# Layer 1's attention with the exponentials as stationary operand and the values, with a column of ones, as moving operand

### What is the reference?

```python
def sink_attention(qb, k, v, sink, mask):
    s = jnp.einsum('bqhgd,bkhd->bhgqk', qb, k).astype(jnp.float32) * (HEAD_DIM ** -0.5)
    if mask is not None:
        s = jnp.where(mask, s, NEG_INF)
    sk = jnp.broadcast_to(sink.astype(jnp.float32)[None, :, :, None, None], s.shape[:-1] + (1,))
    p = jax.nn.softmax(jnp.concatenate([s, sk], axis=-1), axis=-1)[..., :-1]
    return jnp.einsum('bhgqk,bkhd->bqhgd', p.astype(v.dtype), v)

def mixer_window_gqa(h, p, ctx_kv):
    w_qkv, sink, w_out = p
    proj = h @ w_qkv
    ...
    if ctx_kv is None:
        o = blocked_queries(lambda qb: sink_attention(qb, k, v, sink_g, None), q)
        new_kv = (k, v)
    else:
        q, k = axial_rope(q), axial_rope(k)
        o = windowed_sink_attention(q, k, v, ctx_kv[0], ctx_kv[1], sink_g)
    return o.reshape(B, S, nq) @ w_out, new_kv
```

### What does the change do?

Outputs now have queries on partitions: the exponentials of 128 keys by 128 queries are the stationary tile, and 64 columns of values with a column of ones move, so that the 65th column of a result is the denominator. VectorE adds the sink, inverts and multiplies; TensorE turns the result back by a product with the identity (`turn1`), and VectorE copies it. The heads are put in another order on the host (`H1_HEADS`), so that the two heads of a 128-row chunk use two neighbouring key heads, and keys and values are kept once. One exponential covers both heads of a prompt pair, or all the keys of a sample head, of which only 1,280 of 1,536 score columns are made. One piece `kv1` brings the weights of keys and values.

```diff
-            self.pieces.append((("k1",), [(8, 512, kv * 128 + dup * 64, 64, "w_qkv", 1024 + kv * 64, 64)
-                                          for kv in range(4) for dup in range(2)]))
-            self.pieces.append((("v1",), [(8, 256, 0, 256, "w_qkv", 1280, 256)]))
+            self.pieces.append((("kv1",), [(8, 512, 0, 512, "w_qkv", 1024, 512)]))
...
-        for kv in range(4):
+        for kv in range(2):
             for g in range(2):
...
             elif k == "score1p":
...
+                    for hp, bk in ((0, s.bl), (1, s.bh)):
+                        pr = slice(hp * 64, (hp + 1) * 64)
+                        ins = e.matmul(banks[bk[0]][:, t * 256:(t + 1) * 256], k1_v[pr, s.c // 4, kc:kc + 128], q1_v[pr, s.c, s.s * 256:(s.s + 1) * 256],
+                                       start=True, stop=True)
...
+            elif k == "score1s":
...
+                for kt, q0, n, col in S1_SCORES:
+                    ins = e.matmul(banks[s.bks[col // 512][0]][:, col % 512:col % 512 + n], k1_v[pr, s.c // 4, kt * 128:(kt + 1) * 128],
+                                   q1_v[pr, s.c, q0:q0 + n], start=True, stop=True)
...
+            elif k == "pv1p":
+                bank_free(s.bo)
...
+                e.wait_ge(*V.at(("pp", s.p)))
+                for hp in range(2):
+                    for qt in range(2):
+                        col = (hp * 2 + qt) * 65
+                        for t in range(2):
+                            ins = e.matmul(banks[s.bo[0]][:, col:col + 65], pp_slot(s.p)[:, hp * 512 + t * 256 + qt * 128:hp * 512 + t * 256 + qt * 128 + 128],
+                                           v1_v[:, s.s * 2 + t, s.c // 4 * 2 + hp, :], start=t == 0, stop=t == 1)
...
+            elif k == "pv1s":
...
+                for qt in range(2):
+                    col = (s.hp * 2 + qt) * 65
+                    for i, (kt, pc) in enumerate(S1_KEYS[qt]):
+                        ins = e.matmul(banks[s.bo[0]][:, col:col + 65], ps_slot(s.p)[:, pc:pc + 128], v1_v[:, kt, s.c // 4 * 2 + s.hp, :],
+                                       start=i == 0, stop=i == 4)
...
+            elif k == "turn1":
+                bank_free(s.bk)
+                e.wait_ge(*V.at(("os", s.os[1])))
+                for i in range(2):
+                    for qt in range(2):
+                        ins = e.matmul(banks[s.bk[0]][:, (i * 2 + qt) * 128:(i * 2 + qt + 1) * 128], os_slot(s.os[i])[:, qt, :, :].rearrange("p h e -> p (h e)"), ident_t[:, :],
+                                       start=True, stop=True)
...
-                cs = slice(s.hp * 256, (s.hp + 1) * 256)
...
-                    e.matmul(banks[s.bo[0]][:, cs], v1_v[:, kt, s.c // 2, :, :].rearrange("p d e -> p (d e)"),
-                             p_t[:, p % N_P, half * 256:(half + 1) * 256], start=i == 0, stop=i == n - 1)
-                for i, (kt, p, half) in enumerate(s.kts):
-                    ins = e.matmul(banks[s.bd[0]][:, cs], ones_t[:, :], p_t[:, p % N_P, half * 256:(half + 1) * 256], start=i == 0, stop=i == n - 1)
...
-                    e.activation(out=ta[pr, 0:256], in_=banks[s.bd[0]][pr, h2 * 256:(h2 + 1) * 256], func=AF.Ln, bias=sink_t[pr, s.c:s.c + 1]).then_inc(*act_done.up())
-                free(s.bd)
-                e.wait_ge(act_done.handle, act_done.n)
-                e.activation(out=ta[:, 0:256], in_=ta[:, 0:256], func=AF.Exp, scale=-1.0).then_inc(*act_done.up())
...
+                e.activation(out=pp_slot(s.p).rearrange("p (a b) -> p a b", a=2), in_=ps[:, s.bl[0]:s.bl[0] + 2, :], func=AF.Exp, scale=0.125).then_inc(*act_done.up())
...
+                e.activation(out=ps_slot(s.p), in_=ps[:, :, :].rearrange("p a b -> p (a b)")[:, s.bks[0][0] * 512:s.bks[0][0] * 512 + 1280], func=AF.Exp, scale=0.125).then_inc(*act_done.up())
...
+            elif k == "pv1p" or (k == "pv1s" and s.hp == 1):
+                ob = banks[s.bo[0]][:, 0:260].rearrange("p (i e) -> p i e", e=65)
+                dn = den_t[:, s.dn % N_DN, :]
...
+                e.tensor_tensor(dn, ob[:, :, 64], sink_t[:, s.c * 4:s.c * 4 + 4], ALU.add).then_inc(*dve_done.up())
+                own()
+                e.reciprocal(dn, dn).then_inc(*dve_done.up())
...
+                e.tensor_tensor(os_slot(s.o).rearrange("p q h e -> p h q e"), ob[:, :, 0:64].rearrange("p (h q) e -> p h q e", h=2), by, ALU.mult).then_inc(*dve_done.up())
...
+            elif k == "turn1":
...
+                e.tensor_copy(hT[:, s.c:s.c + 2, s.s * 256:(s.s + 1) * 256], banks[s.bk[0]][:, :].rearrange("p (c t) -> p c t", c=2)).then_inc(*dve_done.up())
```

More of the change, by code:

```diff
@@ L23 @@
 LAM_INIT0 = 0.8 - 0.6 * math.exp(0.0)
-N_TA, N_TD, N_SQ, N_P, N_STG, N_XB, N_RS = 3, 3, 4, 6, 2, 2, 2
+N_TA, N_TD, N_SQ, N_P, N_STG, N_XB, N_RS = 3, 3, 4, 8, 2, 2, 2
+N_PP, N_PS, N_OS, N_DN = 4, 3, 4, 2
 DGRP = ((0, 8), (8, 16), (16, 24), (24, 31))
+H1_HEADS = [4 * (2 * (c // 4) + hp) + c % 4 for c in range(8) for hp in range(2)]
+H1_COLS = np.concatenate([np.arange(h * 64, h * 64 + 64) for h in H1_HEADS])
+S1_SCORES = ((0, 0, 128, 0), (3, 128, 128, 128), (1, 128, 128, 256), (2, 0, 128, 384), (1, 0, 128, 512), (2, 128, 128, 640), (4, 0, 256, 768), (5, 0, 256, 1024))
+S1_KEYS = (((0, 0), (2, 384), (1, 512), (4, 768), (5, 1024)), ((3, 128), (1, 256), (2, 640), (4, 896), (5, 1152)))
 class Step(dict):
@@ L313, in convln, with heads1 @@
             self.add("capply", c=c, g=g, rn=rn, td=self.n("td"), ver=ver, last=c == 3)
+    def heads1(self, two, ver, hfree):
+        (s, c0, o0), (_, _, o1) = two
+        self.add("turn1", s=s, c=c0, os=(o0, o1), bk=self.bank(6 if ver == "p1" else 7), ver=ver, hfree=hfree if s == 0 and c0 == 0 else None, g=s // 2)
     def prompt1(self):
@@ L337, in prompt1 @@
         mi = 4
-        units = [(s, c, hp) for s in range(4) for c in range(8) for hp in range(2)]
+        self.add("v1ones", n=8, ver="p1")
+        units = [(s, c) for s in range(4) for c in range(8)]
         held = {}
[L340 to L348, removed]
+        late = []
+        for i in range(-1, 32):
+            if i + 1 < 32:
+                s, c = units[i + 1]
+                sl = (i + 1) % 2 * 2
+                held[(s, c)] = self.n("pp")
+                self.add("score1p", s=s, c=c, bl=self.bank(sl), bh=self.bank(sl + 1), p=held[(s, c)], ver="p1")
             if i < 0:
                 continue
-            if i % 8 == 7:
+            if i % 4 == 3:
                 self.mod_piece(1, mi, mbk, mi == 4)
                 mi += 1
[L354 to L360, removed]
+            s, c = units[i]
+            o = self.n("os")
+            self.add("pv1p", s=s, c=c, p=held[(s, c)], bo=self.bank(4 + i % 2), o=o, dn=self.n("dn"), ver="p1")
+            late.append((s, c, o))
+            if len(late) == 3:
+                self.heads1(late[:2], "p1", "p1_hfree")
+                late = late[2:]
+        self.heads1(late, "p1", "p1_hfree")
         self.mod_end(1, 1, mbk)
@@ L473, in sample1 @@
                 pend = r
-        w = self.piece(("k1",))
-        for kv in range(4):
+        w = self.piece(("kv1",))
+        for kv in range(2):
             r = dict(bk=self.bank(), W=512, tab="E", tcol=0, dst="k1", c=kv, col=0, xb=self.n("xb"), td=self.n("td"), td2=self.n("td"),
                      ver="s1", big_free=None)
-            self.add("rope_mm", w=w, cc=kv, src=0, h=None, wfirst=kv == 0, wlast=kv == 3, **r)
+            self.add("rope_mm", w=w, cc=kv, src=0, h=None, wfirst=kv == 0, wlast=False, **r)
             self.add("rope_fin", b2=self.bank(), **pend)
@@ L481, in sample1 @@
         self.add("rope_fin", b2=self.bank(), **pend)
-        w = self.piece(("v1",))
         for tl in range(4):
-            self.add("vcopy", w=w, tl=tl, N=256, dst="v1", bk=self.bank(), wfirst=tl == 0, wlast=tl == 3, ver="s1")
+            self.add("vcopy", w=w, tl=tl, N=256, dst="v1", bk=self.bank(), wfirst=False, wlast=tl == 3, ver="s1")
         self.add("pemark", name="s1_hfree")
+        self.add("v1ones", n=6, ver="s1")
         units = [(c, hp) for c in range(8) for hp in range(2)]
         held = {}
[L488 to L499, removed]
+        late = []
+        bo = None
+        for i in range(-2, 16):
+            if i + 2 < 16:
+                c, hp = units[i + 2]
+                held[(c, hp)] = self.n("ps")
+                self.add("score1s", c=c, hp=hp, bks=[self.bank(hp * 3 + k) for k in range(3)], p=held[(c, hp)], ver="s1")
             if i < 0:
@@ L503, in sample1 @@
             if hp == 0:
-                bo, bd = self.bank(6), self.bank(7)
-            self.add("pv1", who="s", s=0, c=c, hp=hp, kts=[(kt, held[(c, hp)][kt // 2], kt % 2) for kt in range(6)], bo=bo, bd=bd,
-                     ta=self.n("ta") if hp == 1 else None, ver="s1", hfree="s1_hfree" if i == 1 else None, g=0, hcol=0)
+                bo = self.bank(6)
+                o = self.n("os")
+            self.add("pv1s", c=c, hp=hp, p=held[(c, hp)], bo=bo, o=o, dn=self.n("dn") if hp == 1 else None, ver="s1")
+            if hp == 1:
```

(162 more changed lines are left out.)

63 lines of the change are left out of this document (15 added, 48 removed).

### Where does the old version spend its time?

The page is one execution under the profiler, slowest core; times in us unless marked ns, Lnnn a source line. Parts: engine busy times, 40 slices in busy tenths (PEclk is TensorE's granted clock), DMA queues, the critical chain, the costliest instruction groups (busy, mean ns, idle before and its releaser), DMA issues.

```text
span 1870.5 us, 23637 instructions; the slowest of 8 cores (1851.1 to 1870.5 us)
## 1 busy us (share of the span) xinstructions
PE 1539.3 (82%) x7972; PEld 722.9 (39%) x7972; DVE 499.5 (27%) x854; ACT 691.6 (37%) x1235; POOL 190.1 (10%) x210
## 2 busy tenths in 40 slices
PE   0795875899999786998899999788786899787756
PEld 0343651334444333443344444233221344255544
DVE  0312334342110421224312201543213310352201
ACT  1423347531111353775511113543445511355201
POOL 1000000001111010000011011000000122300111
PEclk9997886899999988558899999899887899899889
DMA  9765460225657586461356577644000499952899
GB/s 186 91 98 123 73 91 0 31 38 69 88 54 76 84 82 113 68 91 23 46 68 79 65 73 100 211 85 68 1 1 0 51 139 126 112 80 30 99 132 112
DMA packets 273203, 147.70 MB, mean 79 GB/s; under 512 B 115776, under 2 KB 262720, under 8 KB 273088
## 3 DMA queue, kind: packets, MB, share of 16 engines
q0 software_dynamic: 256992, 122.11, 54.6%
q1 hardware_dynamic: 16096, 24.07, 4.1%
HBM read 256.73 MB, written 11.53 MB: 143 GB/s over the span
## 4 chain that ended last, share of the span: by engine, by line
PE 67%; DMA 13%; ACT 8%; issue 6%; DVE 5%; SPq 0%; ACTq 0%; DVEq 0%; POOL 0%; POOLq 0%
PE ps L708 43%; PE ps L738 3%; PE ps L833 3%; DMA s_wb<-w_down 3%; PE ps L732 3%; PE ps L913 3%; DMA s_wb<-w_gu 3%; DVE s_td L1150 2%; DMA s_wb<-modw 2%; PE ps L844 2%; PE ps L916 2%; ACT s_sqr L948 2%; PE ps L885 2%; PE ps L856 1%; DMA k0T<-s_stg 1%
## 5 line engine op out<-in xcount | busy, mean ns | idle before, releaser
L708 PE MATMUL ps<-s_hT,s_wb 128*128 128x512 bf16 (+2 forms) x3264 | 663.9, 365 | 37.2 <-DMA s_wb<-w_gu 24.9
L708 PEld LDWEIGHTS ps<-s_hT,s_wb 128*128 128x128 bf16 x3264 | 319.1, 100 | 377.5 <-issue 51.5
L708 PE MATMUL ps<-s_big,s_wb 128*128 128x512 bf16 (+1 forms) x1056 | 218.7, 371 | 20.8 <-DMA s_wb<-w_down 20.6
L973 ACT ACTIVATE s_ta<-ps 128x512 f32<-128x512 f32 (+1 forms) x132 | 74.1, 562 | 364.6 <-PE ps L708 364.5
L732 PE MATMUL ps<-s_sqr,s_ones 128*128 128x512 bf16 (+2 forms) x240 | 99.8, 454 | 113.5 <-ACT s_sqr L948 105.1
L1163 DVE TENSOR_TENSOR s_big<-s_ta,ps 128x512 bf16<-128x512 f32 (+1 forms) x132 | 85.0, 644 | 371.0 <-PE ps L708 357.3
L738 PE MATMUL ps<-s_mask1t,s_ones 128*128 128x512 bf16 x660 | 168.7, 418 | 0.0
L1150 DVE SCALAR_TENSOR_TENSOR s_td<-s_M,s_mpar,s_rstd 128x512 f32<-128x512 f32 (+1 forms) x96 | 67.4, 702 | 377.3 <-ACT s_rstd L956 377.3
L1014 ACT ACTIVATE s_p<-ps 128x512 bf16<-128x512 f32 x224 | 126.3, 596 | 84.1 <-PE ps L856 68.7
L708 PEld LDWEIGHTS ps<-s_big,s_wb 128*128 128x128 bf16 x1056 | 105.7, 101 | 133.3 <-issue 26.8
L1331 POOL DMA_DIRECT2D s_wb<-w_gu x88 | 76.9, 878 | 780.7 <-PE ps L708 757.9
(11 more groups left out here) (118 smaller groups left out, 1150.3 us busy)
## 6 DMA issues: line engine op xcount, KB each, us to landing
s_wb<-w_gu POOLq DMA_DIRECT2D x88, 512.0 KB, 8.7
s_wb<-modw POOLq DMA_DIRECT2D x24, 1024.0 KB, 9.6
s_wb<-w_down POOLq DMA_DIRECT2D x32, 704.0 KB, 8.9
s_wb<-w_out POOLq DMA_DIRECT2D x8, 1024.0 KB, 9.3
s_wb<-w_in POOLq DMA_DIRECT2D x6, 1024.0 KB, 9.9
s_xT<-xp SPq DMA_DIRECT2D x2, 2048.0 KB, 32.7
s_wb<-w_in POOLq DMA_DIRECT2D x8, 512.0 KB, 12.7
s_wb<-w_qkv POOLq DMA_DIRECT2D x4, 1024.0 KB, 15.9
```

What stands on the lines that cost most here:

```text
L708: ins = e.matmul(out, a, b, start=i == 0, stop=i == len(pairs) - 1)
L973: e.activation(out=ta_t[:, s.ta % N_TA, 0:s.W], in_=banks[s.bg[0]][:, 0:s.W], func=AF.Silu).then_inc(*act_done.up())
```

### How fast was the old version?

| | us |
|---|---|
| median of 3 runs | 1869.69 |
| the runs | 1867.58, 1869.69, 2046.34 |
| the profiled execution, its own time | 1872.19 |
| its span (slowest core) | 1870.5 |
| TensorE busy | 1539.3 |
| ScalarE busy | 691.6 |
| VectorE busy | 499.5 |

### What was expected?

TensorE was taken to bound the prompt's attention, ScalarE's exponentials the sample's. Savings of 44 and 26 us there, plus about 7 and 3 from key projections, made 80 us, all on the path: 1,790 us, range 1,755 to 1,825.

### Faster or slower?

New time over old: 0.9628, so faster.

The kernel became faster: the ratio to the kernel before is 0.9628, with a 95% interval of 0.9603 to 0.9652. The profiled execution took 1800.68 us (span 1799.0), against 1872.19 before (span 1870.5).

The account below looks back on a forecast made before the run.

Parts of the forecast that it names:

- the prompt's attention: Layer 1's attention over the prompt, 106 us before: TensorE sets the time; forecast taken as 62 us, saving 44.
- the key projections: Layer 1's projections of keys: half go, eight of 1.75 us less what staging holds, saving about 7 and 3 us.
- its own price: Prompt's attention at half clock: 32 pairs of heads at 1.9 us plus 8 make 69 us.
- A pair's scores: Prompt's attention, TensorE at half clock: 1,024 score columns for a pair of heads cost 0.90 us.
- The eight products of values: Prompt's attention, a pair of heads on TensorE: 8 x (32 + 57) ns, load plus columns, make 0.71 us.
- ScalarE's lost logarithms and exponentials: Layer 1's attention: the denominator's logarithm and exponential go; for a prompt pair ScalarE then needs at most 2 x 597 ns.
- 16 x 1.5 and 4 to fill make 28 us, saving 26: Sample's attention: 16 heads at ScalarE's 1.5 us at most, TensorE 1.25, plus 4 to fill; 54 us becomes 28.
- seven microseconds for the key projections of the prompt: Layer 1's projections for the prompt: dropped key products, less what staging still holds, save about 7 us.
- The same term for the sample: Layer 1's projections for the sample: dropped key products save about 3 us.
- The way to slower: Both attention stages: short products at 0.25 us each, prompt pair 3.5 us, sample head 5, kernel about 1,900; slower 0.03.

### Why the prediction had the direction and most of the size

The forecast was 1,790 us, a gain of 80 us: 44 from the prompt's attention, 26 from the sample's, 10 from the key projections. Comparable executions gave 1800.68 against 1872.19, a gain of about 70 us (ratio 0.9628, interval 0.9603 to 0.9652). By the medians of the eight cores it was 50, 12 and 5, and 7 us that nobody forecast, in the long stretches behind; so the total came as near as it did because the misses went both ways.

**Main cause of the gain: the prompt's attention, 106.6 to 56.4 us.** The mechanism was right: less work on TensorE. The size had luck in it. The forecast made 69 us for half clock and near 45 for full clock, and took 62; the clock stayed at half, so its own price was 13 us too high, and 62 was nearer only because it leaned towards a clock that did not come. TensorE set the pace before (busy without a gap at a granted clock of 0.50) and comes nearest to setting it after (9.4 to 9.6 of 10 us, 0.50 again); a pair of heads went from 3.0 us to 1.5. This is read from the traces: the run that put TensorE's products with ones back (59.1 us) brought the clock to 0.93 and so cannot price them. Two prices were too high. A pair's scores were put at 0.90 us and took 0.54: both heads' products, on the two halves of the partitions, now stand in one group and start two by two. Putting the four in another order changed nothing (56.8 us). The eight products of values were put at 0.71 us, with the loads of their stationary tiles added to their columns; they took 0.53, where the columns alone come to 0.46 by the forecast's own price, so most of the loads was hidden.

**What the forecast did not say: two fifths of this gain needed ScalarE as well.** It named ScalarE's lost logarithms and exponentials among what goes and priced only what ScalarE still had to do. With those two logarithms and one exponential put back for each pair, the stage took 77.8 us: ScalarE's turn of 2.37 us then set the pace, and the kernel took 1821.94 us. So with TensorE's work cut alone the stage would have gained about 29 us, and the other 21 came from the denominators' move to VectorE, which had room.

**The step that failed: the sample's attention, "16 x 1.5 and 4 to fill make 28 us, saving 26".** It took 42.2 us and saved 11.6. The sum compared busy times of engines and left out two things. First, there is one output bank (a PSUM buffer for the results of two heads), so the values of the next two heads cannot start until VectorE has added, inverted and multiplied; TensorE waited 10.0 us for that. With two output banks, and the turns behind the last head, the stage took 32.3 us and the kernel 1791.74, so the one bank cost 10 us. Second, the price of TensorE's work was taken at nearly full clock because this stage had 0.94 before; after the change it was 0.52 to 0.56 on all eight cores, and a head costs TensorE 1.84 us instead of the 1.25 of the forecast, more than the 1.5 that was forecast for the pace. That is the rest: with two banks TensorE was busy for 10.0 of 10 us at 0.50, and a head took 1.84 us. With longer products put among the short ones, and one bank, the clock rose to 0.96, but they cost what it gave (45.3 us).

**A second term was too large: seven microseconds for the key projections of the prompt.** Half of these products go; the forecast allowed for staging, but by too little. The products did end 7.1 us earlier on the slowest core (720.3 against 727.4 us), but the first score came only 1 us earlier, and 2 us over the cores. The stage behind waits for keys and values to be stored through two staging tiles, and the stored bytes are the same: four tiles of 256 KB instead of eight of 128, whose landing took 6.3 us instead of 4.5. In the trace ScalarE waits 11.3 us for stored keys and 10.8 us for stored values before it can fill a staging tile again, and TensorE 17.2 us before the first score; no run took the stores away. The same term for the sample, where nothing is stored, was forecast at 3 us and came as 3.2.

**The way to slower did not come.** The forecast named one way to end slower: each short product costing 0.25 us, what a product of 256 columns cost. In the prompt the short ones cost 0.07 us each.

### What carries over to other kernels?

When a stage gets short, list every wait that the old length covered, such as the release of each PSUM bank, the stores in front, the chain on the engine that inherited the work. Price TensorE at both clock levels, and do not carry the old granted clock over to a stage whose mix of products changes. Where two engines were both nearly full, say of each cut how far it would go alone: here TensorE's alone would have stopped at ScalarE's 78 us.

### What did the runs show of the hardware?

Added work cost nearly nothing where the clock came back with it: 128 products of 252 columns, put into the prompt's stage, went with a granted clock of 0.93 instead of 0.50, and the stage took 59.1 us instead of 56.4. The forecast took the level of before for the sample's stage and a middle of both levels for the prompt's. The rows have the prompt's stage after the change at 0.50, and also with 15.7 us of 512-column products ahead of it (0.98 from 735 to 740 us, 0.50 from 740 on); the sample's stage at 0.50 with two output banks, where TensorE was busy 10.0 of 10 us; and the same stage at 0.96 (1.00 from 1600 to 1610 us) with one output bank, waits of 1.25 us and eight products of 256 columns for each head among the short ones. Which property of the added products brought the clock back was not isolated.

Short products were cheaper than their loads and columns added up: eight with 65 columns each, every one with a stationary tile of its own, took 0.53 us at a granted clock of 0.50 and 0.24 us at 1.00.
